# A block prepared in straight code behind the lead blocks, two selections turned earlier, and a hinted branch

## The chip, the cores and the metric

The kernel runs on one core of a Trainium2 chip. The metric is the device time of one execution in microseconds, the median over several runs. The profile is of one execution; its times count from the start of its span.

## The reference, cut to what matters

One inference step of a one-layer decoder: 256 prompt tokens and 8 times 4 sample tokens, 288 in all, of width 1024. Attention and a state-space mixer come first; behind them stands a mixture of experts, in which the change lies:

```python
logits = h @ w_router + b_router            # 288 tokens, 32 experts
top_v, top_i = top_k(logits, 4)             # 4 experts for each token
gates = softmax(top_v)
# for each expert e and the tokens that chose it:
a   = x @ w1[e] + b1[e]                     # 1024 -> 2048
mid = min(a[:, :1024], 7) * sigmoid(1.702 * min(a[:, :1024], 7)) * (clip(a[:, 1024:], -7, 7) + 1)
out += gate * (mid @ w2[e] + b2[e])         # 1024 -> 1024
```

All 32 experts are used, so all their weights (32 times 12 MB in float32) are read once.

## The kernel before

**Weights.** Each expert's weights come in 12 pieces of 1 MB: pieces 0 to 7 belong to the first product, 8 to 11 to the second. SBUF has 22 slots for pieces, used in a ring. SyncE's queue (SP) issues every piece. The first 22 are issued while attention still runs; each later one (`refill`, L527) waits until TensorE has used the piece that lies in its slot, in the order of the turns.

**Blocks.** An expert's tokens are worked on in blocks of at most 32. For a block, VectorE (DVE) compares token positions with slot numbers (`sel`), TensorE (PE) multiplies the tokens by that (`gather`, L1755), DVE copies the gathered rows from PSUM, PE transposes them (`columns`, L1792), DVE copies the columns (`xe`). Then PE adds the first bias (`first_bias`, L1802), makes the first product (L1809), transposes the gated middle (L1836), makes the second product (L1817) and adds the rows back to the tokens (`sum_back`, L1783 and L1781). For adding back it needs the selection with gates (`selg`, four copies, L1274 and L1275) turned by PE (L1841) and copied by ScalarE (ACT) into `selT`.

**Lead and loop.** Experts are served in turns. The first three blocks of the first expert are written out in straight code (`lead_blocks`, L1857 first products, L1866 second products, L1879 selections turned): the products of blocks 1 and 2 are interleaved piece by piece, so that each weight piece is used by all three. Everything after is in loops that run on PE, ACT and DVE alike (`run_experts`): first a branch (`beyond_lead`, L370) over the code for a fourth and later blocks of the first expert, which is run only if the expert has over 96 tokens; then for each of the 31 other experts three nested loops (L359 to L364) that run one pass for each block. On PE the passes of the 31 turns are written out; DVE and ACT loop over the turns. In a pass, PE also gathers the tokens of the following block. DVE's part of a pass is `next_block`: selection for this block, gating of the one before, gathered rows and columns, gated selection.

For the first block of turn 1, which follows the lead blocks, `sel`, the gathered rows and the columns are made in DVE's first pass of that loop (with the gating left out by an `If`), behind both gated selections of the lead. PE adds back lead block 0, turns selection 1, adds back block 1, turns selection 2, gathers, transposes and adds the bias, all behind the second products.

Of the kernel before, what the change touches and what calls it, by code (L numbers as in the profile page):

```python
# [124 lines left out]
def decoder_step(nc, I, O):  # L125

    with ExitStack() as ctx:
# [68 lines left out]
        sel_lead = uni[:, 6976:6976 + 2 * 3 * CAP].rearrange("p (b t s) -> p b t s", b=LEAD - 1, t=3)  # L196

# [147 lines left out]
        following_count = nc.tensor.alloc_register()  # L345

        def run_experts(eng, block_of, named=False, between=None):
# [19 lines left out]

            def beyond_lead(count):
                name = expert_at(eng, 0) if named else None
                with eng.If(count > LEAD * CAP):  # L370
                    with eng.Fori(LEAD * CAP, CHUNKS * CAP, CAP) as c:
                        with eng.If(count > c):
                            one(0, name, nc.s_assert_within(c, 0, CHUNKS * CAP - CAP, skip_runtime_bounds_check_because="the loop gives 3 to 8 times CAP"))

            if eng is nc.tensor:
                eng.reg_load(following_count, cnt[0:1, 0:1])
                beyond_lead(eng.snap(following_count, min_val=1, max_val=NTOK))
                eng.reg_load(following_count, cnt[0:1, 1:2])
                for turn in range(1, NEXP):
                    expert(turn, turn, eng.snap(following_count, min_val=1, max_val=NTOK))  # L380
                    if turn == BIAS_TURN:
                        between()
            else:
                beyond_lead(eng.value_load(cnt[0:1, 0:1], min_val=1, max_val=NTOK))
                with nc.Fori(1, NEXP, engines=[eng.engine]) as e:
                    expert(None, e, eng.value_load(cnt[0:1, bass.ds(e, 1)], min_val=1, max_val=NTOK))
# [269 lines left out]
        def _(act):  # L656
# [187 lines left out]
            selection_of(1)  # L844
# [25 lines left out]
        def _(dve):  # L870
# [418 lines left out]
            dve.wait_ge(S["cntr"], 1)  # L1289
            link(ts(nblk[:, 0, :], nblk[:, 0, :], 1.0 / CAP, ROUND, ALU.mult, ALU.add))  # L1290
# [22 lines left out]
            gating(3, 7, ps[:, 7, 0:NQ], mt_lead[2])  # L1313
            for b in (1, 2):
                dve.wait_ge(S["selT_ps"], b)
                gated_selection(first_gates, sel_lead[:, b - 1])

            def next_block(n, e, first):
# [4 lines left out]
                with dve.If(n > LEAD):  # L1323
                    gating(n)
# [8 lines left out]
            def dve_pass(n, turn, e, first):  # L1333
                next_block(n, e, first)
# [22 lines left out]
        def _(pe):  # L1357
# [420 lines left out]
            def sum_back(t, rows=y):  # L1778

                if t == 2:  # L1780
                    return mm(ps[:, 4, 0:NQ], selT[:, 2 * P:], rows, start=False, stop=True, skip_group_check=True)  # L1781
                for q in range(4):
                    ins = mm(ps[:, q, NQ * t:NQ * t + NQ], selT[quarter(q), P * t:P * t + P], rows[quarter(q), :], start=False, stop=True, skip_group_check=True)  # L1783
# [69 lines left out]
            def lead_blocks():  # L1853
# [64 lines left out]
                ins.then_inc(S["out_ps"], 1)  # L1918
                pe.wait_ge(S["mt"], 2)
# [4 lines left out]
                for k in range(8, NPIECE - 1):  # L1924
                    if k > 9:
                        second_product(1, k)
                    second_product(2, k).then_inc(S["w_used"], 1)
                second_product(1, 11).then_inc(S["out_ps"], 1)
                second_product(2, 11).then_inc(S["out_ps"], 1)
                for b, rows in enumerate((lin, sig)):  # L1930
                    pe.wait_ge(S["y"], b + 1)
                    pe.wait_ge(S["selT"], b + 1)
                    for t in range(3):
                        sum_back(t, rows)
                    selection(b + 1)
                gather(LEAD)
                gathered_columns(LEAD)
# [52 lines left out]
```

## Time and profile before

| | |
|---|---|
| median of 3 runs | 1200.01 us (1199.82 to 1200.24) |
| the profiled execution, device time | 1199.19 us |
| its span in the profile | 1197.4 us |
| TensorE busy / VectorE busy / ScalarE busy | 1075.3 / 412.7 / 153.7 us |
| mean granted TensorE clock | 0.961 of full |
| moved by DMA | 446.27 MB |
| passes of the expert loops behind the lead blocks (ACT, L849) | 48 |

A matmul in float32 is shown as two matmuls and two weight loads. PE stands for the matmuls, PEld for the weight loads; a q behind an engine's name (SPq, PEldq) means its instruction sequencer: branches, register loads, DMA issues. "Issue" as the reason of idle time means that the profile shows nothing that the engine waited for. The median stands 0.8 us above the profiled execution's time.

### The profile page before, as it was taken

To read this page: it belongs to the slowest core of one execution; us is meant where nothing else is said; L and a number is where in the kernel's file an instruction comes from. 1 tells how busy PE (TensorE), PEld (TensorE's weight loads), DVE (VectorE), ACT (ScalarE), POOL (GpSimd) and SP (SyncE) were. 2 spreads that over 40 slices of the span, in tenths; PEclk is the share of its full clock that TensorE was granted. 3 is DMA by queue.
4 is the path that set the end of the run, shared out by engine and by line. 5 is a ranking of instruction groups with operands and counts; after the bars stand their busy time and mean duration, and the time that the engine had idled before them with its cause. 6 is when DMAs were issued, how large, how long until landed. Compare 5 with 4: busy or idle time off the path is not lost.

```text
span 1197.4 us, 29647 instructions
## 1 busy us (share of the span) xinstructions
PE 1075.3 (90%) x10873; PEld 501.2 (42%) x10873; DVE 412.7 (34%) x1242; ACT 153.7 (13%) x346; POOL 81.4 (7%) x115
## 2 busy tenths in 40 slices
PE   8997899997999999899989786999889878999985
PEld 7775555533443444344434231344334323444332
DVE  5999765533232222222222111232223212222221
ACT  3213542300000000000000000000000000000001
POOL 2179400000000000000000000000000000000000
PEclk9998999999999999999998978999999989999898
DMA  8824785997999999999999999999999999999995
GB/s 216 300 90 136 284 288 228 357 370 286 390 420 419 421 420 421 420 420 417 418 420 421 419 420 420 420 407 420 420 420 413 419 420 421 415 420 420 421 420 231
DMA packets 80890, 446.27 MB, mean 373 GB/s; under 512 B 16800, under 2 KB 18144, under 8 KB 31776
## 3 DMA queue, kind: packets, MB, share of 16 engines
q1 hardware_dynamic: 80800, 445.00, 92.3%
q8 instruction: 65, 1.06, 0.4%
q14 instruction: 25, 0.20, 0.0%
HBM read 442.46 MB, written 2.51 MB: 372 GB/s over the span
## 4 chain that ended last, share of the span: by engine, by line
PE 54%; SPq 19%; DMA 18%; issue 4%; DVE 3%; ACT 2%; POOL 0%; DVEq 0%; POOLq 0%; ACTq 0%
SPq L527 17%; PE ps L1809 16%; PE ps L1817 8%; DMA tmp<-in_w_moe_dram 7%; DMA ring<-in_w_moe_dram 6%; PE ps L1405 4%; PE ps L1755 4%; PE ps L1802 3%; PE ps L1783 3%; PE ps L1677 2%; DMA x<-in_w_moe_dram 2%; DMA uni<-in_w_moe_dram 2%; PE ps L1857 2%; PE ps L1792 1%; PE ps L1781 1%
## 5 line engine op out<-in xcount | busy, mean ns | idle before, releaser
L1809 PE MATMUL ps<-ring,uni 128*32 128x512 f32 x1608 | 198.6, 619 | 38.7 <-DMA ring<-in_w_moe_dram 25.7
L1809 PEld LDWEIGHTS ps<-ring,uni 128*32 128x32 f32 x1608 | 52.7, 111 | 175.4 <-issue 111.2
L1299 DVE TENSOR_SCALAR uni<-ps 128x256 f32<-128x256 f32 x51 | 21.7, 425 | 284.9 <-PE ps L1809 275.4
L1817 PE MATMUL ps<-ring,uni 128*32 128x256 f32 x1856 | 110.3, 381 | 9.5 <-DMA ring<-in_w_moe_dram 9.5
L1329 DVE COPY uni<-ps 128x256 f32<-128x256 f32 x48 | 20.4, 425 | 201.5 <-PE ps L1792 201.5
L849 ACT ACTIVATE uni<-uni 128x256 f32<-128x256 f32 x48 | 20.0, 416 | 527.4 <-DVE uni L1299 527.4
L1755 PE MATMUL ps<-uni 128*32 128x256 f32 x1248 | 79.4, 388 | 3.2 <-DVE uni L1322 2.6
L1817 PEld LDWEIGHTS ps<-ring,uni 128*32 128x32 f32 x1856 | 56.1, 110 | 52.3 <-DMA ring<-in_w_moe_dram 14.5
L1405 PE MATMUL ps<-accT,ring 128*128 128x288 f32 x256 | 65.9, 416 | 0.6 <-issue 0.6
L1783 PE MATMUL ps<-uni 32*128 32x256 f32 x816 | 62.6, 424 | 0.7 <-ACT uni L834 0.7
L1783 PEld LDWEIGHTS ps<-uni 32*128 32x128 f32 x816 | 39.3, 197 | 49.0 <-issue 46.8
L1322 DVE TENSOR_TENSOR uni<-low,uni 128x96 f32 x48 | 12.4, 259 | 125.8 <-issue 113.6
L1405 PEld LDWEIGHTS ps<-accT,ring 128*128 128x128 f32 x256 | 48.9, 194 | 15.6 <-issue 2.4
L1802 PE MATMUL ps<-uni 32*32 32x512 f32 x416 | 54.9, 599 | 0.0
L1755 PEld LDWEIGHTS ps<-uni 128*32 128x32 f32 x1248 | 35.9, 111 | 39.8 <-issue 19.6
L1274 DVE TENSOR_TENSOR uni<-uni 128x64 f32<-128x64 f32 x204 | 44.5, 218 | 7.8 <-PE ps L1879 6.4
L1308 DVE COPY uni<-ps 128x256 f32<-128x256 f32 x51 | 21.7, 425 | 73.3 <-PE ps L1836 65.2
L1809 PE MATMUL ps<-x,uni 128*32 128x512 f32 x336 | 45.4, 606 | 1.2 <-DMA x<-in_w_moe_dram 1.2
L1809 PE MATMUL ps<-tmp,uni 128*32 128x512 f32 x256 | 36.2, 666 | 7.1 <-DMA tmp<-in_w_moe_dram 5.8
L851 ACT ACTIVATE uni<-ps 128x384 f32<-128x384 f32 x48 | 23.6, 491 | 140.1 <-PE ps L1841 140.1
L853 ACT ACTIVATE uni<-ps 128x256 f32<-128x256 f32 x48 | 18.5, 385 | 168.5 <-PE ps L1817 168.5
L1275 DVE TENSOR_TENSOR uni<-uni 32x32 f32<-32x32 f32 x204 | 37.0, 181 | 2.1
(405 smaller groups left out, 1274.7 us busy)
## 6 DMA issues: line engine op xcount, KB each, us to landing
ring<-in_w_moe_dram SPq DMA_DIRECT2D x212, 1024.0 KB, 24.7
tmp<-in_w_moe_dram SPq DMA_DIRECT2D x35, 1024.0 KB, 26.9
x<-in_w_moe_dram SPq DMA_DIRECT2D x34, 1024.0 KB, 25.9
kv_rows<-in_w_moe_dram SPq DMA_DIRECT2D x18, 1024.0 KB, 26.6
w_glu<-in_w_moe_dram SPq DMA_DIRECT2D x17, 1024.0 KB, 26.8
mixer<-in_w_moe_dram SPq DMA_DIRECT2D x17, 1024.0 KB, 26.9
uni<-in_w_moe_dram SPq DMA_DIRECT2D x17, 1024.0 KB, 25.9
accT<-in_w_moe_dram SPq DMA_DIRECT2D x17, 1024.0 KB, 23.8
```

The costliest lines, as they stand in the source:

```text
L527: sp.dma_start(slot(turn, k), piece(following[later - 1], k2)).then_inc(landed(turn, k), 16)
L851: A(selT, ps[:, 5, 0:3 * P], ACT.Copy).then_inc(S["selT"], 1)
L1274: tt(selg[:, 0:2, q, :], chosen[:, 0:2, :], gb[:, 0:2, :], ALU.mult)
L1275: ins = tt(selg[rows, 2, q, :], chosen[rows, 2, :], gb[rows, 2, :], ALU.mult)
L1405: ins = mm(ps[:, 4 + n % 2, 0:NTOK], w_in[:, c // 4, j, P * (c % 4):P * (c % 4) + P], accT[:, j, :], start=(j == 0), stop=(j == J - 1))
L1677: ins = mm(ps[:, 4 * t + 2 * a + c, :], src[:, kb, t0:t0 + P], w_out[:, 4 * a + kb, 512 * c:512 * c + 512], start=(kb == 0), stop=(kb == 3))
L1755: ins = mm(ps[quarter(q), bank, 0:NQ], chosen[:, t, :], h[:, t, NQ * q:NQ * q + NQ], start=(t == 0), stop=(t == 2), skip_group_check=True)
L1783: ins = mm(ps[:, q, NQ * t:NQ * t + NQ], selT[quarter(q), P * t:P * t + P], rows[quarter(q), :], start=False, stop=True, skip_group_check= ...
L1802: mm(hidden(q, bank), pick[quarter(q), :], b1_rows[quarter(q), :].rearrange("p (g n) -> p g n", g=2), start=True, stop=False, skip_group_c ...
L1809: ins = mm(hidden(q), xe[:, k % 2, quarter(k // 2)], slot(turn, k)[:, :, NQ * q:NQ * q + NQ], start=False, stop=(k == 7), skip_group_check ...
L1817: ins = mm(ps[quarter(q), 7, 0:NQ], mt[:, m, quarter(k - 8)], slot(turn, k)[:, m, NQ * q:NQ * q + NQ], start=(k == 8 and m == 0), stop=(k ...
L1857: ins = mm(hidden(q, 5 + b), xe_lead[b][:, k % 2, quarter(k // 2)], slot(0, k)[:, :, NQ * q:NQ * q + NQ], start=False, stop=(k == 7), skip ...
```

## The change

- PE's branch over the code for the blocks beyond 96 tokens gets a hint ("likely taken"), which is placed between the last two second products of the lead blocks. The two register loads that stood ahead of and behind the branch are made before the second products of blocks 1 and 2.
- The first block of turn 1 is prepared by DVE in straight code: its positions and gates (`next_at`) and `sel` are computed behind `lead_rows(1)`, `pick` behind the gating of the third lead block, and the rows, columns and gated selection ahead of the loops. As this block is a fourth block of expert 0 if that has over 96 tokens, and the first of expert 1 otherwise, positions, gates and `pick` are formed by arithmetic with `beyond` and `within`. In DVE's loop the whole of `next_block` now stands under `If(n > LEAD)`.
- Selection 1 is turned between second products, and copied by ACT to two buffers of its own (`selT_lead`); selection 2 is turned behind the gather. PE gathers directly behind the adding back of lead block 0.
- `expert_at` for the blocks beyond is read only within the branch.

```diff
+            def further_blocks(count):
+                name = expert_at(eng, 0) if named else None
+                with eng.Fori(LEAD * CAP, CHUNKS * CAP, CAP) as c:
...
             def beyond_lead(count):
-                name = expert_at(eng, 0) if named else None
                 with eng.If(count > LEAD * CAP):
-                    with eng.Fori(LEAD * CAP, CHUNKS * CAP, CAP) as c:
...
+                    further_blocks(count)
             if eng is nc.tensor:
-                eng.reg_load(following_count, cnt[0:1, 0:1])
-                beyond_lead(eng.snap(following_count, min_val=1, max_val=NTOK))
-                eng.reg_load(following_count, cnt[0:1, 1:2])
+                eng.br_lt(lead_count, LEAD * CAP + 1, on_true="within_lead", on_false="beyond_lead").branch_hint(lead_hint[0])
+                with nc.body("beyond_lead", valid_engines=[eng.engine]):
+                    further_blocks(eng.snap(lead_count, min_val=1, max_val=NTOK))
+                    eng.br("within_lead")
+                nc.switch_bb("within_lead")
...  ACT, between the copies of the lead blocks' second products
+                if b == 0:
+                    act.wait_ge(S["selT_ps"], 2)
+                    A(selT_lead[0][1], ps[:, 5, 0:2 * P], ACT.Copy)
+                    A(selT_lead[1][1], ps[:, 5, 2 * P:3 * P], ACT.Copy).then_inc(S["selT"], 1)
-            selection_of(1)
             selection_of(2)
...  DVE, behind lead_rows(1) and the wait for cntr
+            beyond, within = next_at[:, 0, 0:1], next_at[:, 0, 1:2]
+            link(ts(beyond, nblk[:, 0, 0:1], LEAD * CAP + (CAP - 1) / 2, None, ALU.is_gt))
+            ts(within, beyond, -1.0, 1.0, ALU.mult, ALU.add)
+            stt(next_at[:, 1, :], posm[:, 0, :], -float(LEAD * CAP), posm[:, 1, :], ALU.add, ALU.subtract)
+            link(ts(next_at[:, 3, :], gate[:, 0, :], beyond, None, ALU.mult))
+            stt(next_at[:, 2, :], next_at[:, 1, :], beyond, posm[:, 1, :], ALU.mult, ALU.add)
+            link(stt(next_at[:, 3, :], gate[:, 1, :], within, next_at[:, 3, :], ALU.mult, ALU.add))
+            dve.wait_ge(S["selg"], 2)
+            tt(sel, slot_of(P), bc(next_at[:, 2, :].unsqueeze(2), [P, 3, CAP]), ALU.is_equal).then_inc(S["sel"], 1)
...  DVE, behind gating(3)
+            link(ts(pick, two, beyond, None, ALU.mult))
+            stt(pick, one, within, pick, ALU.mult, ALU.add).then_inc(S["pick"], 1)
             for b in (1, 2):
                 dve.wait_ge(S["selT_ps"], b)
                 gated_selection(first_gates, sel_lead[:, b - 1])
+            dve.wait_ge(S["gath"], LEAD + 1)
+            dve.tensor_copy(xs, ps[:, 6, 0:NQ]).then_inc(S["xs"], 1)
+            dve.wait_ge(S["xeT_ps"], LEAD + 1)
+            dve.tensor_copy(xe, ps[:, 6, NQ:2 * NQ].rearrange("p (m c) -> p m c", c=P)).then_inc(S["xe"], 1)
+            dve.wait_ge(S["selT_ps"], LEAD)
+            gated_selection(bc(next_at[:, 3, :].unsqueeze(2), [P, 3, CAP]))
...
             def dve_pass(n, turn, e, first):
-                next_block(n, e, first)
+                with dve.If(n > LEAD):
+                    next_block(n, e, first)
...  PE, in lead_blocks behind the second products of block 0
+                pe.reg_load(lead_count, cnt[0:1, 0:1])
+                pe.reg_load(following_count, cnt[0:1, 1:2])
                 pe.wait_ge(S["mt"], 2)
                 second_product(1, 8)
                 turned(2, ps[:, 7, 0:NQ])
                 second_product(1, 9)
                 pe.wait_ge(S["mt"], 3)
-                for k in range(8, NPIECE - 1):
-                    if k > 9:
-                        second_product(1, k)
-                    second_product(2, k).then_inc(S["w_used"], 1)
+                second_product(2, 8).then_inc(S["w_used"], 1)
+                second_product(2, 9).then_inc(S["w_used"], 1)
+                second_product(1, 10)
+                pe.wait_ge(S["y"], 1)
+                selection(1)
+                second_product(2, 10).then_inc(S["w_used"], 1)
                 second_product(1, 11).then_inc(S["out_ps"], 1)
+                lead_hint.append(pe.mark_branch_hint_location())
                 second_product(2, 11).then_inc(S["out_ps"], 1)
-                for b, rows in enumerate((lin, sig)):
-                    pe.wait_ge(S["y"], b + 1)
-                    pe.wait_ge(S["selT"], b + 1)
-                    for t in range(3):
-                        sum_back(t, rows)
-                    selection(b + 1)
+                for t in range(3):
+                    sum_back(t, lin)
+                pe.wait_ge(S["y"], 2)
                 gather(LEAD)
+                pe.wait_ge(S["selT"], 2)
+                selection(2)
+                for t in range(3):
+                    sum_back(t, sig, selT_lead[0][1], selT_lead[1][1])
                 gathered_columns(LEAD)
                 first_bias()
```

## Rows read from the trace of the kernel before

**Rows 1.** Page, moved GB/s in 40 equal slices of the span.
```profile
GB/s 216 300 90 136 284 288 228 357 370 286 390 420 419 421 420 421 420 420 417 418 420 421 419 420 420 420 407 420 420 420 413 419 420 421 415 420 420 421 420 231
```

**Rows 2.** Windows: PE, PEld, DVE, ACT, POOL busy; PEclk, DMA share, GB/s.
```profile
289.00:302.00 13.00, 7.36 (x58) 2.40 (x62) 2.65 (x12) 0.00 (x0) 0.00 (x0) 0.74 0.20 62
302.00:389.00 87.00, 83.40 (x970) 36.41 (x961) 22.46 (x85) 6.46 (x15) 0.00 (x0) 1.00 1.01 420
389.00:1180.00 791.00, 711.27 (x7878) 296.40 (x7873) 190.56 (x721) 55.18 (x128) 0.00 (x0) 0.96 1.01 419
```

**Rows 3.** Timeline of SP's queue, weight pieces issued (start us, us).
```profile
257.16 14.38 SPq L527 DMA_DIRECT2D ring<-in_w_moe_dram  x8
...
281.85 0.33 SPq L527 DMA_DIRECT2D w_glu<-in_w_moe_dram  x1
299.75 0.34 SPq L527 DMA_DIRECT2D mixer<-in_w_moe_dram  x1
301.44 3.24 SPq L527 DMA_DIRECT2D ring<-in_w_moe_dram  x4
```

**Rows 4.** Timeline of PE from the last lead second product to turn 1.
```profile
281.58 1.15 PE L1783 MATMUL ps<-uni 32*128 32x256 f32 x16
282.66 0.70 PE L1781 MATMUL ps<-uni 128*128 128x256 f32 x2
283.19 0.49 PE L1879 MATMUL ps<-low,uni 128*128 128x128 f32 x3
284.36 1.15 PE L1783 MATMUL ps<-uni 32*128 32x256 f32 x16 [0.67 <-ACT uni L834]
...
289.03 1.50 PE L1755 MATMUL ps<-uni 128*32 128x256 f32 x24 [2.57 <-DVE uni L1322]
291.17 0.48 PE L1792 MATMUL ps<-low,uni 128*128 128x128 f32 x2 [0.64 <-DVE uni L1327]
291.57 1.06 PE L1802 MATMUL ps<-uni 32*32 32x512 f32 x8
297.61 1.93 PE L1809 MATMUL ps<-mixer,uni 128*32 128x512 f32 x8 [4.97 <-issue]
299.29 1.11 PE L1809 MATMUL ps<-ring,uni 128*32 128x512 f32 x4
```

**Rows 5.** Branches and register load on PE's sequencer (ns min/median/max, first and last start).
```profile
L370 PEldq COMPARE_BRANCH  x1: 3837/3837/3837, 292.0 to 292.0; - x1
...
L360 PEldq COMPARE_BRANCH  x62: 67/83/353, 296.5 to 1184.8; - x62
...
L359 PEldq COMPARE_BRANCH  x62: 73/150/242, 313.8 to 1185.2; - x62
...
L376 PEldq TENSOR_LOAD <-cnt x1: 491/491/491, 291.3 to 291.3; - x1
```

**Rows 6.** Chain of waits at the step from turn 1 to turn 2.
```profile
315.44 0.63 issue
316.07 7.07 PE ps L1809 x64
```

**Rows 7.** Timeline of DVE at the loops' first two entries.
```profile
288.71 0.26 DVE L1322 TENSOR_TENSOR uni<-low,uni 128x96 f32 x1 [3.47 <-issue]
...
297.28 0.26 DVE L1322 TENSOR_TENSOR uni<-low,uni 128x96 f32 x1 [3.75 <-issue]
```

**Rows 8.** Timeline of DVE behind lead_rows(1), and of PE.
```profile
248.29 0.18 DVE L1290 TENSOR_SCALAR nblk<-nblk 128x32 f32<-128x32 f32 x1
248.51 0.18 DVE L1291 TENSOR_SCALAR nblk<-nblk 128x32 f32<-128x32 f32 x1
...
249.30 0.42 DVE L1284 COPY uni<-ps 128x256 f32<-128x256 f32 x1
...
250.88 0.51 PE L1792 MATMUL ps<-low,uni 128*128 128x128 f32 x2
```

**Rows 9.** Timeline of ACT at the copy of lead block 1.
```profile
280.86 0.39 ACT L843 ACTIVATE uni<-ps 128x256 f32<-128x256 f32 x1 [6.01 <-PE ps L1866]
```

More of the change, by code:

```diff
@@ L196, in decoder_step @@
         sel_lead = uni[:, 6976:6976 + 2 * 3 * CAP].rearrange("p (b t s) -> p b t s", b=LEAD - 1, t=3)
+        selT_lead = [selT[:, 0:2 * P], glu_b], [selT[:, 2 * P:3 * P], uni[:, 7168:7168 + P]]
+        next_at = uni[:, 7296:7296 + 12].rearrange("p (k t) -> p k t", k=4)
         e_tmp = tmp[:, 0:2048].rearrange("p (a i t) -> p a i t", a=2, i=NI)
@@ L345, in decoder_step @@
         following_count = nc.tensor.alloc_register()
+        lead_count = nc.tensor.alloc_register()
+        lead_hint = []
         def run_experts(eng, block_of, named=False, between=None):
@@ L366, in expert @@
                                         one(turn, name, first)
+            def further_blocks(count):
+                name = expert_at(eng, 0) if named else None
+                with eng.Fori(LEAD * CAP, CHUNKS * CAP, CAP) as c:
+                    with eng.If(count > c):
+                        one(0, name, nc.s_assert_within(c, 0, CHUNKS * CAP - CAP, skip_runtime_bounds_check_because="the loop gives 3 to 8 times CAP"))
             def beyond_lead(count):
-                name = expert_at(eng, 0) if named else None
                 with eng.If(count > LEAD * CAP):
-                    with eng.Fori(LEAD * CAP, CHUNKS * CAP, CAP) as c:
-                        with eng.If(count > c):
-                            one(0, name, nc.s_assert_within(c, 0, CHUNKS * CAP - CAP, skip_runtime_bounds_check_because="the loop gives 3 to 8 times CAP"))
+                    further_blocks(count)
             if eng is nc.tensor:
-                eng.reg_load(following_count, cnt[0:1, 0:1])
-                beyond_lead(eng.snap(following_count, min_val=1, max_val=NTOK))
-                eng.reg_load(following_count, cnt[0:1, 1:2])
+                eng.br_lt(lead_count, LEAD * CAP + 1, on_true="within_lead", on_false="beyond_lead").branch_hint(lead_hint[0])
[3 more added lines that the diff above has]
+                nc.switch_bb("within_lead")
                 for turn in range(1, NEXP):
@@ L1313, in _ @@
             gating(3, 7, ps[:, 7, 0:NQ], mt_lead[2])
+            one, two = bc(stack[:, 1:2], [P, CAP]), bc(stack[:, 0:1], [P, CAP])
+            link(ts(pick, two, beyond, None, ALU.mult))
+            stt(pick, one, within, pick, ALU.mult, ALU.add).then_inc(S["pick"], 1)
             for b in (1, 2):
@@ L1322, in next_block @@
                 tt(sel, ib, pb, ALU.is_equal).then_inc(S["sel"], 1)
-                with dve.If(n > LEAD):
-                    gating(n)
+                gating(n)
                 dve.tensor_copy(pick, bc(stack[:, bass.ds(e, 1)], [P, CAP])).then_inc(S["pick"], 1)
@@ L1776, in second_biases, with sum_back @@
                 pe.wait_ge(S["comb"], 3)
-            def sum_back(t, rows=y):
+            def sum_back(t, rows=y, slots_01=selT_lead[0][0], slots_2=selT_lead[1][0]):
                 if t == 2:
-                    return mm(ps[:, 4, 0:NQ], selT[:, 2 * P:], rows, start=False, stop=True, skip_group_check=True)
+                    return mm(ps[:, 4, 0:NQ], slots_2, rows, start=False, stop=True, skip_group_check=True)
                 for q in range(4):
-                    ins = mm(ps[:, q, NQ * t:NQ * t + NQ], selT[quarter(q), P * t:P * t + P], rows[quarter(q), :], start=False, stop=True, skip_group_check=True)
+                    ins = mm(ps[:, q, NQ * t:NQ * t + NQ], slots_01[quarter(q), P * t:P * t + P], rows[quarter(q), :], start=False, stop=True, skip_group_check=True)
                 return ins
```

## The prediction, made before the change was timed

> **What bounds the kernel now.** I read the throughput in slices first, because a reader who starts with the busy shares is misled: TensorE is busy 90% of the span and yet does not set the end. From 330 us almost to the last slice the DMA moves about 420 GB/s [rows 1], and the windows say the same at 302 to 389 (420) and 389 to 1180 (419) [rows 2]. That is its ceiling here: no slice of the span is more than 1 GB/s above 420. In that long stretch TensorE is busy 711.27 of 791 us, so 80 us of it are idle. What sets the end is therefore the stream of weight pieces: 1 MB at 420 GB/s is 2.5 us a piece, and a microsecond in which the stream stands still is a microsecond at the end.
>
> So the question is where the stream stands still. The windows show one place that the change can reach: from 289 to 302 only 62 GB/s are moved [rows 2], which is a loss of 13 x (1 - 62/420) = 11.1 us. SP's queue shows why: the last slot that the lead blocks free is refilled at 281.85, the next refill comes at 299.75 and the one after at 301.44 [rows 3]. All 22 slots were full and nobody freed one. The slot of 299.75 is that of piece 0's place in turn 1, freed by the first eight matmuls of L1809, which start at 297.61 [rows 4]. From there on slots come free faster than pieces arrive (7.07 us for eight pieces [rows 6]), so the stream never waits like this again, and the moment of that first release carries through to the end.
>
> Last I read TensorE's timeline between its last lead second product and that matmul. It waits four times: 0.67 for ACT's copy of a turned selection, 2.57 for DVE's `sel`, 0.64 for DVE's copy of the gathered rows, and 4.97 for nothing that the profile shows [rows 4]. Together 8.85 us. The 2.57 comes from the entry of DVE's loops, 3.47 us of loop instructions ahead of `sel` [rows 7]. The 4.97 is mostly one instruction: the branch over the unused code on TensorE's sequencer takes 3.84 us, while the loops' 62 branches at L359 and 62 at L360 never take over 0.35 [rows 5]. A branch that is 3.5 us longer than all its like was waiting for instructions.
>
> **The change, part by part.**
>
> *The three data waits.* `sel` for the coming block is now made some 40 us earlier, and the gather stands right behind the adding back of block 0, so the 2.57 goes. The copy of the rows then has selection 2 and the adding back of block 1 as cover: 0.49, 1.15 and 0.70 of matmuls [rows 4] against about 0.6 of waiting; the 0.64 goes too. Selection 1 is turned before the last three second products, so its copy has about 2.6 us of them as cover, and the 0.67 goes. If one of these covers were gone, its own wait would come back and no more. Saved: 0.67 + 2.57 + 0.64 = 3.9.
>
> *Seams.* Where two groups of matmuls abut, the next starts a little before the drawn end of the one before (281.58 + 1.15 = 282.73, next start 282.66 [rows 4]). Three seams with a wait become seams without one, at about 0.1 each: 0.3 saved.
>
> *The hinted branch and the register loads.* Before, the first register load runs at 291.3, so the sequencer was through with the first bias by then, 1.3 us before its matmuls end at 292.63 [rows 4, 5]. From the branch's end at 295.8 to the first matmul at 297.61 are 1.8 us, some 0.4 of them a second load, so about 1.4 is loop entry. With the target at hand and no loads there, the branch should cost what its like cost, 0.08 to 0.15 [rows 5], and 1.4 + 0.1 + 0.1 less the 1.3 of lead leaves 0.3; at the step from turn 1 to turn 2 the same sort of entry leaves 0.63 [rows 6]. I take 0.4, between 0 and 0.63. Saved: 4.97 - 0.4 = 4.6. The hint stands about 7 us ahead of the branch, more than the 3.84 that it must hide. [...] No row of before can show a hint.
>
> *The register loads in their new place.* Two loads of at most 0.49 [rows 5] stand ahead of a second product. Bounds: nothing, if the sequencer's lead of 1.3 covers them, and 0.98 if nothing does. I take 0.2, near the lower end, because that lead is measured and the loads are shorter than it.
>
> *VectorE's new work behind lead_rows(1).* Three linked small instructions at the pace of 0.22 (248.29 to 248.51 [rows 8]), three unlinked at about 0.15, and one comparison of 0.26 [rows 7] make about 1.4 us ahead of the copy that ran at 249.30 to 249.72. It moves to about 251.1, while TensorE's transposes that need it started at 250.88 [rows 8]: 0.2 us late, with 0 and 1.4 as bounds (all hidden, nothing hidden). SP's wait for the block counts, computed behind it, ends 1.4 later, but its next refill waits for TensorE until 257.16 [rows 3], so that stays hidden. A late lead block also frees its slots late; that moves the dry point of the stream with it and cancels.
>
> *Hidden elsewhere.* `pick` (two short instructions) delays a gated selection that TensorE wants more than 1 us later. ACT gets two copies for one in a stretch where it had been idle 6.01 us [rows 9]. Turning selection 1 early adds 0.33 to 0.49 ahead of the last two slot releases of the lead, with some 8 us of pieces still under way. In the loops, DVE passes once through an empty turn: two entries of 3.47 and 3.75 [rows 7] behind its last gated selection (about 289.6) put the next `sel` at 296.8, and TensorE asks for it at about 297.3. Were it 2 us later, the stream would not feel it, because by then seven slots, 17 us of pieces, are free.
>
> [...]
>
> *Sum.* 3.9 + 0.3 + 4.6 + 0.8 - 0.2 - 0.2 = 9.2 us. The first release moves from 299.75 to about 290.5, just as the stream runs dry, and the standstill shrinks from 11.1 to about 1.9 us. It is made on the execution of 1199.2 us, which becomes 1190.0; the median is 0.8 higher, so 1190.8 us.
>
> **The rivals.**
>
> 1. *The hint brings nothing, the straight code does.* The branch still takes 3.84 and TensorE starts after a gap of about 4.0 instead of 0.4: 3.6 less, and perhaps the 0.8 of the clock: gain 4.8 to 5.6, about 1194.8 us. For it: nothing in this trace shows a hint at work. Against: the wait is one fetch, and 7 us lie ahead of it.
> 2. *The hint drives out code that is still needed.* The adding back and the gather follow the hint, and if the announced page displaces theirs, a second wait of 3.84, less about 1 of sequencer lead, stands there besides the first: a gain of about 2, near 1198 us. [...] Against it stand the loops: a pass, of which the 64 matmuls of L1809 are only a part [rows 6], is jumped back over in at most 0.24 us at L359 [rows 5], so more than the current piece of code is kept.
> 3. *The gain is given back.* If TensorE were late for a later slot, the stream would stand still there. Against: with 80 us of idle TensorE up to 1180, and 419 against 420 GB/s, there are under 2 us of such standstill; they move along with everything. It would give 1198 to 1200 us.
> 4. *Slower: loop code loses its place.* The inserted instructions shift all later code of TensorE. If a pass then had to fetch at its jumps, each miss would cost 3.84. TensorE's 80 us of idle time and the 9 gained take 23 misses; from there on it is slower, and with one for each of the 48 passes, 184 us, the end would come near 1295 us. Against: the shift is a few instructions, and 124 loop branches without one miss [rows 5] do not look like luck of position.
>
> **How the numbers follow.** The forecast gets 0.70, rival 1 0.17, rival 2 0.05, rival 3 0.04, rival 4 0.04. A measurement of this kernel can tell about 0.2%, 2.4 us, from no change. The forecast, rival 1 and part of rival 2 lie beyond that: faster 0.89; the rest of rival 2 and rival 3: same 0.07; slower 0.04. The forecast's own range is 1189.4 to 1192: with no gap at the branch and no slips the gain is 10.0, 0.6 beyond that is scatter of the runs, and with the slips at 1.0 it is 8. The range runs on to take in rival 1, to 1195.6.
>
> **What would show it.** In the profile after: the standstill between 289 and 302 shrinks to about 2 us and the first refill of turn 1 is issued near 290.5; the branch at the end of the lead takes about 0.1 instead of 3.84; L1809 starts near 289.2 at full clock with a gap of about 0.4; the gather stands directly behind L1781; from 302 on the DMA moves 420 as before, everything some 9 us earlier. I am wrong if the branch still takes microseconds, if a new wait opens between 282 and 289, or if the stream shows new gaps behind 302.

## The result, and the profile after

The changed kernel takes 1190.19 us (median of 5 runs, 1188.33 to 1197.66) against 1200.24 (1199.82 to 1200.90) for the kernel before beside it: the ratio is 0.9923, 95% interval 0.9907 to 0.9940. Three later groups of runs of the same program gave medians of 1188.93, 1191.24 and 1190.64. The forecast was 1190.8.

The profiled execution of the changed kernel happens to be the slowest of its five, 1197.66 us. Before it is compared with anything, a reader should look at where it is late. The timeline of SP's queue has the first refill of the lead and the first of turn 1 (start us, us):

```profile
265.24 14.38 SPq L536 DMA_DIRECT2D ring<-in_w_moe_dram  x8
...
298.11 0.34 SPq L536 DMA_DIRECT2D mixer<-in_w_moe_dram  x1
```

The lead's first refill stands at 265.24, where [rows 3] have 257.16. These 8 us are lost ahead of anything that the change touches: TensorE is 3.7 us late by 230 (L1730 starts at 230.00, the same line, L1700 in the kernel before, at 226.31), and 8.1 us by the second group of the lead's first products (L1887 at 253.55, L1857 before at 245.46). In between it ran for a time at a lower clock; the windows of this execution (columns as in [rows 2]) show a granted clock of 0.58 at 240 to 252:

```profile
240.00:252.00 12.00, 11.39 (x84) 4.16 (x84) 7.62 (x41) 1.74 (x3) 0.00 (x0) 0.58 1.01 424
```

In the kernel before the same window has 1.00 and 132 matmuls:

```profile
240.00:252.00 12.00, 11.91 (x132) 4.60 (x136) 6.84 (x33) 1.74 (x3) 0.00 (x0) 1.00 1.01 419
```

So I read the change from another execution of the same program, e1_after_again (1189.21 us, span 1187.4), whose lead begins at 256.97. Its throughput in slices, from the page:

```profile
GB/s 224 290 96 133 279 302 211 355 380 384 419 421 419 421 420 421 420 418 421 418 421 419 420 420 420 405 418 419 421 420 410 420 420 421 417 421 420 421 419 227
```

The dip of [rows 1], 286 in the tenth slice, is gone. The windows of e1_after_again:

```profile
289.00:302.00 13.00, 11.96 (x143) 5.12 (x139) 3.22 (x11) 0.91 (x2) 0.00 (x0) 1.00 0.90 370
302.00:389.00 87.00, 81.43 (x965) 36.09 (x957) 22.46 (x85) 6.45 (x15) 0.00 (x0) 1.00 1.01 420
```

From 289 to 302 there are 370 GB/s instead of 62 [rows 2], which is a standstill of 13 x (1 - 370/420) = 1.55 us instead of 11.1. From 302 on the stream moves 420 as before. SP's queue in e1_after_again:

```profile
256.97 14.38 SPq L536 DMA_DIRECT2D ring<-in_w_moe_dram  x8
...
282.27 0.33 SPq L536 DMA_DIRECT2D w_glu<-in_w_moe_dram  x1
289.83 0.34 SPq L536 DMA_DIRECT2D mixer<-in_w_moe_dram  x1
290.67 2.90 SPq L536 DMA_DIRECT2D ring<-in_w_moe_dram  x4
```

From the first refill of the lead to the first of turn 1 are 32.86 us; before they were 299.75 - 257.16 = 42.59 [rows 3]. TensorE's timeline of e1_after_again shows what went (start us, us, [idle before <- releaser]):

```profile
278.80 0.55 PE L1909 MATMUL ps<-low,uni 128*128 128x128 f32 x3
279.28 1.07 PE L1896 MATMUL ps<-tmp,uni 128*32 128x256 f32 x16
...
282.00 1.15 PE L1813 MATMUL ps<-uni 32*128 32x256 f32 x16
283.08 0.70 PE L1811 MATMUL ps<-uni 128*128 128x256 f32 x2
283.71 1.50 PE L1785 MATMUL ps<-uni 128*32 128x256 f32 x24
285.14 0.55 PE L1909 MATMUL ps<-low,uni 128*128 128x128 f32 x3
285.62 1.15 PE L1813 MATMUL ps<-uni 32*128 32x256 f32 x16
286.70 0.70 PE L1811 MATMUL ps<-uni 128*128 128x256 f32 x2
287.23 0.39 PE L1822 MATMUL ps<-low,uni 128*128 128x128 f32 x2
287.55 1.06 PE L1832 MATMUL ps<-uni 32*32 32x512 f32 x8
288.54 1.07 PE L1839 MATMUL ps<-mixer,uni 128*32 128x512 f32 x8
289.43 3.62 PE L1839 MATMUL ps<-ring,uni 128*32 128x512 f32 x32
...
297.65 1.50 PE L1785 MATMUL ps<-uni 128*32 128x256 f32 x24 [0.95 <-DVE uni L1352]
```

From the first adding back (L1813) to the first product (L1839) no row has a wait; the four of [rows 4] are gone. The branch of e1_after_again, which stands in L383 now, on TensorE's sequencer (columns as in [rows 5]):

```profile
L383 PEldq COMPARE_BRANCH  x1: 493/493/493, 286.5 to 286.5; - x1
```

### The profile page after: what moved, and what is told of

It is laid out like the page before. It is cut to its first block, busy times and chain, and to the rows that moved or that the text cites. A ratio compares the mean times of both kernels' runs of the same rounds, so it can differ in the third digit from the quotient of the medians.

```text
span 1195.9 us, 29693 instructions
## 1 busy us (share of the span) xinstructions
PE 1076.3 (90%) x10873; PEld 499.2 (42%) x10873; DVE 413.0 (35%) x1249; ACT 153.6 (13%) x347; POOL 78.6 (7%) x115
## 3 DMA queue, kind: packets, MB, share of 16 engines
q8 instruction: 64, 1.05, 0.4%
## 4 chain that ended last, share of the span: by engine, by line
PE 55%; DMA 18%; SPq 17%; issue 3%; DVE 3%; ACT 2%; DVEq 1%; POOL 0%; POOLq 0%; ACTq 0%
PE ps L1839 17%; SPq L536 15%; PE ps L1847 9%; DMA ring<-in_w_moe_dram 8%; DMA tmp<-in_w_moe_dram 5%; DMA uni<-in_w_moe_dram 5%; PE ps L1785 4%; PE ps L1435 3%; PE ps L1832 3%; PE ps L1813 3%; PE ps L1707 2%; PE ps L1887 2%; PE ps L1822 1%; PE ps L1811 1%; PE ps L1866 1%
## 5 line engine op out<-in xcount | busy, mean ns | idle before, releaser
L1839 PE MATMUL ps<-ring,uni 128*32 128x512 f32 x1608 | 196.9, 615 | 38.5 <-DMA ring<-in_w_moe_dram 26.7
L1839 PEld LDWEIGHTS ps<-ring,uni 128*32 128x32 f32 x1608 | 52.2, 111 | 173.9 <-issue 109.1
L1320 DVE TENSOR_SCALAR uni<-ps 128x256 f32<-128x256 f32 x51 | 21.6, 424 | 273.5 <-PE ps L1839 264.0
L1785 PE MATMUL ps<-uni 128*32 128x256 f32 x1248 | 80.3, 391 | 1.6 <-DVE uni L1352 0.9
L1435 PE MATMUL ps<-accT,ring 128*128 128x288 f32 x256 | 65.9, 417 | 0.6 <-issue 0.6
L1813 PE MATMUL ps<-uni 32*128 32x256 f32 x816 | 61.0, 415 | 0.0
L1813 PEld LDWEIGHTS ps<-uni 32*128 32x128 f32 x816 | 38.3, 192 | 46.6 <-issue 45.1
L1785 PEld LDWEIGHTS ps<-uni 128*32 128x32 f32 x1248 | 36.2, 111 | 38.7 <-issue 19.8
L1839 PE MATMUL ps<-x,uni 128*32 128x512 f32 x336 | 45.3, 605 | 1.3 <-DMA x<-in_w_moe_dram 1.3
L1839 PE MATMUL ps<-tmp,uni 128*32 128x512 f32 x256 | 34.3, 634 | 7.2 <-DMA tmp<-in_w_moe_dram 5.8
## 6 DMA issues: line engine op xcount, KB each, us to landing
tmp<-in_w_moe_dram SPq DMA_DIRECT2D x35, 1024.0 KB, 26.9
kv_rows<-in_w_moe_dram SPq DMA_DIRECT2D x18, 1024.0 KB, 26.6
w_glu<-in_w_moe_dram SPq DMA_DIRECT2D x17, 1024.0 KB, 26.6
```

Of the source, the lines that this page charges most:

```text
L1435: ins = mm(ps[:, 4 + n % 2, 0:NTOK], w_in[:, c // 4, j, P * (c % 4):P * (c % 4) + P], accT[:, j, :], start=(j == 0), stop=(j == J - 1))
L1785: ins = mm(ps[quarter(q), bank, 0:NQ], chosen[:, t, :], h[:, t, NQ * q:NQ * q + NQ], start=(t == 0), stop=(t == 2), skip_group_check=True)
L1813: ins = mm(ps[:, q, NQ * t:NQ * t + NQ], slots_01[quarter(q), P * t:P * t + P], rows[quarter(q), :], start=False, stop=True, skip_group_ch ...
L1839: ins = mm(hidden(q), xe[:, k % 2, quarter(k // 2)], slot(turn, k)[:, :, NQ * q:NQ * q + NQ], start=False, stop=(k == 7), skip_group_check ...
```

## The experiments

All edits are made on the changed kernel, except in e3_hint_alone. "Distance" is the way from the first refill of the lead to the first refill of turn 1, read in each profile from the same two lines of SP's queue as above. "Gap" is TensorE's idle time ahead of the first product of turn 1. "Rest" is the execution's own time less the moment of that refill.

| kernel | profiled execution | lead refill | refill of turn 1 | distance | rest | branch | gap |
|---|---|---|---|---|---|---|---|
| before | 1199.19 | 257.16 | 299.75 | 42.59 | 899.44 | 3.84 | 4.97 |
| after | 1197.66 | 265.24 | 298.11 | 32.87 | 899.55 | 0.50 | 0 |
| e1_after_again | 1189.21 | 256.97 | 289.83 | 32.86 | 899.38 | 0.49 | 0 |
| e2_no_hint | 1196.96 | 258.88 | 297.42 | 38.54 | 899.54 | 5.46 | 4.74 |
| e3_hint_alone | 1193.36 | 256.49 | 293.79 | 37.30 | 899.57 | 0.40 | 0.55 |
| e4_gather_four | 1194.76 | 257.01 | 295.29 | 38.28 | 899.47 | 2.16 | 1.47 |
| e5_after_third | 1191.26 | 258.93 | 291.79 | 32.86 | 899.47 | 0.49 | 0 |
| e6_later_sum | 1192.14 | 259.87 | 292.61 | 32.74 | 899.53 | 0.50 | 0.64 |
| e7_hint_behind_gather | 1196.47 | 257.36 | 296.58 | 39.22 | 899.89 | 6.13 | 5.44 |
| e8_page_shift | 1190.99 | 258.73 | 291.60 | 32.87 | 899.39 | 0.49 | 0 |
| e9_warm_0 | 1193.66 | 258.56 | 294.04 | 35.48 | 899.62 | 2.87 | 2.18 |
| e10_warm_41 | 1198.55 | 260.37 | 298.92 | 38.55 | 899.63 | 5.43 | 4.76 |
| e11_early_hint | 1187.91 | 255.90 | 288.76 | 32.86 | 899.15 | 0.49 | 0 |
| e12_early_hint_warm_41 | 1203.45 | 263.57 | 303.32 | 39.75 | 900.13 | 6.64 | 5.96 |

Two columns carry most of what follows. The rest is 899.2 to 900.1 us in all fourteen, though the refill moves over 14.6 us: a microsecond of the first release is a microsecond at the end. And the distance of an unchanged program repeats within 0.01 us (32.86, 32.86, 32.87, 32.87), while its time scatters by several microseconds with the lead refill (256.97 to 265.24). The distance therefore measures an edit far better than one time does.

**e1_after_again**: the changed kernel as it is.

> The changed kernel unaltered, for a profile of a typical execution. The profiled execution of the change took 1197.66 us where its other four runs took 1188.33 to 1190.33. If the 8 us belong to that execution (the first freed slot of the lead is refilled at 265.24 us there, at 257.16 before), a typical one refills it at 257.2 +- 1 and issues the first refill of turn 1 at about 290, near 1190 us in all. If the change itself makes the lead late, the first refill of the lead stands near 265 again.

Median 1188.93 us (4 runs, 1188.66 to 1189.21) against 1200.43, ratio 0.9907 (0.9893 to 0.9921). The profile is the one shown above. The 1197.66 of the first profile was no property of the program.

**e2_no_hint**: the straight code without the hint.

```diff
-                ....branch_hint(lead_hint[0])
...
-                lead_hint.append(pe.mark_branch_hint_location())
```

> The changed kernel without the hint alone. If the hint is what shortens the branch: the branch takes 3.8 us again, TensorE stands still for 3.5 to 4 us ahead of turn 1, and the time rises by 3.4 to 4.4 us (with half clock after the wait by up to 0.8 more), to 1193.5 to 1195. Rival, the branch is short because the code around it was reordered: within 0.5 us of the changed kernel.

Median 1196.67 us (6 runs, 1194.58 to 1198.46), ratio 0.9972 (0.9960 to 0.9984), so more was lost than expected. The branch and TensorE's timeline in e2_no_hint:

```profile
L383 PEldq COMPARE_BRANCH  x1: 5455/5455/5455, 288.4 to 288.4; - x1
```

```profile
289.47 1.06 PE L1832 MATMUL ps<-uni 32*32 32x512 f32 x8
295.27 1.93 PE L1839 MATMUL ps<-mixer,uni 128*32 128x512 f32 x8 [4.74 <-issue]
```

The distance is 38.54: without the hint 5.68 us of the 9.73 are lost and 4.05 kept. The branch takes 5.46 us, not the 3.84 of [rows 5]. The windows around it in e2_no_hint:

```profile
288.00:290.00 2.00, 2.00 (x28) 1.11 (x20) 0.42 (x1) 0.13 (x1) 0.00 (x0) 1.00 0.98 410
290.00:292.00 2.00, 0.53 (x8) 0.00 (x0) 1.45 (x9) 0.00 (x0) 0.00 (x0) 1.00 0.91 377
```

and in the kernel before, whose branch ran at 292.0:

```profile
290.00:292.00 2.00, 1.36 (x18) 0.51 (x14) 0.74 (x2) 0.00 (x0) 0.00 (x0) 1.00 0.20 82
292.00:294.00 2.00, 0.63 (x8) 0.00 (x0) 1.47 (x9) 0.00 (x0) 0.00 (x0) 1.00 0.07 20
```

Before, the branch came when the stream had run dry, 20 to 82 GB/s; here it comes while weight pieces move at 377 to 410. The 6.13 of e7_hint_behind_gather (397 GB/s at 288 to 290, within its branch) and the 6.64 of e12_early_hint_warm_41 (426 at 294 to 296) go the same way. That is a correlation; whether a fetch of code queues behind weight pieces was not tried by itself. When the packets started in each run is shown behind e12_early_hint_warm_41.

The fetches can be counted. The pages of e1_after_again and then of e2_no_hint have one instruction queue that moves 16 KB a packet (packets, MB, share of 16 engines' span; 1.05 MB / 64 is 16 KB):

```profile
q8 instruction: 64, 1.05, 0.4%
```

```profile
q8 instruction: 65, 1.06, 0.4%
```

What one such packet holds is called a block of code below. In e1_after_again q8 moves one packet between 283.5 and 284.5, over 2 us ahead of the branch at 286.5, and one between 289 and 290.5. In e2_no_hint it moves three: between 284.5 and 286, between 290.5 and 292, and between 294 and 296, the last two behind the branch's start at 288.4. So a packet ahead of the branch is there without the hint too, and shows nothing by itself; what differs is the packet within the branch. Which code a packet holds the trace doesn't say. What it shows of the hint is its effect: with it the branch takes 0.49, without it 5.46.

**e3_hint_alone**: the kernel before with the hint and the early register loads, and nothing else of the change.

```diff
+                eng.br_lt(lead_count, LEAD * CAP + 1, ...).branch_hint(lead_hint[0])
...
+                pe.reg_load(lead_count, cnt[0:1, 0:1])
+                pe.reg_load(following_count, cnt[0:1, 1:2])
...
+                lead_hint.append(pe.mark_branch_hint_location())
```

> The kernel before with the hinted branch and the two earlier register loads alone; selections and the first block of turn 1 stay as they were. If the gain adds up from independent terms: the 4.97 us of standstill ahead of turn 1 shrink to 0 to 0.6, the other three waits (3.9 us) stay, and it is 4.4 to 5.8 us faster than before, near 1195. Rival, the straight code is needed for the hint to pay (or the other way): under 2 us faster.

Median 1193.59 us (6 runs, 1193.04 to 1198.36), ratio 0.9955 (0.9941 to 0.9970). TensorE's timeline and branch in e3_hint_alone:

```profile
288.35 1.50 PE L1762 MATMUL ps<-uni 128*32 128x256 f32 x24 [2.56 <-DVE uni L1329]
290.49 0.48 PE L1799 MATMUL ps<-low,uni 128*128 128x128 f32 x2 [0.64 <-DVE uni L1334]
...
292.51 1.07 PE L1816 MATMUL ps<-mixer,uni 128*32 128x512 f32 x8 [0.55 <-issue]
```

```profile
L381 PEldq COMPARE_BRANCH  x1: 403/403/403, 290.6 to 290.6; - x1
```

The data waits of [rows 4] stand as they were, 2.56 and 0.64; only the last one falls, from 4.97 to 0.55, and the first eight matmuls run at the full clock (1.07 instead of 1.93; granted 1.00 at 292 to 294). The distance falls by 5.29 us. With 4.05 for the straight code alone that makes 9.34 of the 9.73 found together: two edits, nearly independent.

**e4_gather_four**: 72 more matmuls of work ahead of turn 1, to see whether TensorE's time there is time at the end, or is given back by the stream (rival 3). The gather of the coming block is done four times over.

```diff
-                for t in range(3):
+                for t in list(range(3)) * times:
...
-                gather(LEAD)
+                gather(LEAD, times=4)
```

> The changed kernel with the gather of the first block of turn 1 made four times over in place (same values), some 72 more matmuls, 4.3 us of TensorE time ahead of the first release of turn 1. If a microsecond of that release is a microsecond at the end: 4.0 to 4.6 us slower than the changed kernel, near 1194.5. Rival, TensorE's idle time in the later stretch (some 80 us) takes it up: within 0.5 us of the changed kernel.

Median 1196.40 us (12 runs, 1193.35 to 1206.13), ratio 0.9977 (0.9959 to 0.9995). TensorE's timeline and branch in e4_gather_four:

```profile
283.76 5.39 PE L1785 MATMUL ps<-uni 128*32 128x256 f32 x96
...
294.01 1.06 PE L1839 MATMUL ps<-mixer,uni 128*32 128x512 f32 x8 [1.47 <-issue]
```

```profile
L383 PEldq COMPARE_BRANCH  x1: 2157/2157/2157, 290.4 to 290.4; - x1
```

The gather took 3.89 us more, and in this longer code the branch takes 2.16 us and leaves a gap of 1.47. Distance +5.42, profiled execution +5.55 against e1_after_again: one for one. That is above the expected 4.0 to 4.6, because the branch got longer as well. Rival 3 falls. The medians differ by 7.5, with a scatter of 13 us; the profiled execution has its lead refill at 257.01, and where the slower ones lost their time no trace shows.

**e5_after_third and e8_page_shift**: e5_after_third is the changed kernel again, beside e6_later_sum. e8_page_shift was to shift TensorE's code by 172 register moves behind the warm-up loop; none of them is in the trace, and its instruction packets stand where those of e1_after_again do (26.6 and 26.9 us behind the lead refill), so it is the changed kernel once more.

```diff
+            for place in range(172):
+                pe.reg_mov(lead_count, place)
```

> The changed kernel once more, to stand beside the next three on the same chip: 1188.5 to 1190.5 us, first refill of turn 1 about 32.9 us behind the first refill of the lead (256.97 and 289.83 us in the profile of its last run).

> [...] If the hint's own lead counts: 0.5 us or less and no change.

e5_after_third: 1191.24 us (6 runs, 1189.58 to 1192.55), ratio 0.9920 (0.9899 to 0.9940), 0.7 above what was expected, with the expected distance. e8_page_shift: 1190.64 us (4 runs, 1189.68 to 1190.99), ratio 0.9913 (0.9887 to 0.9939). On the shift of code it says nothing.

**e6_later_sum**: the adding back of lead block 1 moved out of the lead into the first pass of turn 1, to free the first slot sooner. The edit also holds 56 register moves, which like those of e8_page_shift left nothing in the trace.

```diff
+                    if k == 1 and turn < 2:
+                        with pe.If(n < LEAD + 1):
+                            for t in range(3):
+                                sum_back(t, sig, selT_lead[0][1], selT_lead[1][1])
...
-                for t in range(3):
-                    sum_back(t, sig, selT_lead[0][1], selT_lead[1][1])
```

> [...] If TensorE's chain to the first release still sets the stream's restart: 1.5 us earlier release, the remaining standstill of the stream (1.55 us at 289 to 302) shrinks to 0.2 or less, and the kernel is 1.0 to 1.6 us faster than the changed one. Rival, the remaining standstill is the latency of the first piece itself: under 0.4 us.

Median 1190.41 us (6 runs, 1189.14 to 1192.14), ratio 0.9912 (0.9892 to 0.9933); beside it e5_after_third 1191.24, so no difference that the ranges let stand. TensorE's timeline in e6_later_sum:

```profile
289.22 0.47 PE L1824 MATMUL ps<-low,uni 128*128 128x128 f32 x2 [0.63 <-ACT uni L843]
...
291.33 1.06 PE L1841 MATMUL ps<-mixer,uni 128*32 128x512 f32 x8 [0.64 <-issue]
```

The expected gain missed: the distance fell by 0.12 us only. The 1.8 us of matmuls that were moved had been cover for two things at once, ACT's copy ahead of the transposes (now a wait of 0.63) and the entry to turn 1 (now a gap of 0.64). Work off the path can still be what hides a wait.

The last five runs ask where the hint must stand.

**e7_hint_behind_gather**: the hint later, right behind the gather.

```diff
-                lead_hint.append(pe.mark_branch_hint_location())
                 second_product(2, 11).then_inc(S["out_ps"], 1)
...
                 gather(LEAD)
+                lead_hint.append(pe.mark_branch_hint_location())
```

> [...] If the hint itself starts the fetch: the target is there about 2.4 us after it and the branch takes 0.3 to 1.0 us, near 1189.5.

Median 1194.89 us (8 runs, 1193.06 to 1200.07), ratio 0.9959 (0.9941 to 0.9977). Its branch:

```profile
L383 PEldq COMPARE_BRANCH  x1: 6132/6132/6132, 286.9 to 286.9; - x1
```

So late a hint is worth nothing: the branch takes 6.13 where it takes 5.46 without one, and the distance, 39.22, is that of e2_no_hint and 0.68 more.

**e9_warm_0** and **e10_warm_41**: the 20 warm-up matmuls at the start of the program left out, or 21 more of them. The traces show the 20 as 40 matmuls and 40 weight loads (L1392 in e1_after_again), none in e9_warm_0 and 82 of each in e10_warm_41, so 80 instructions less and 84 more ahead of all later code. The start of TensorE's work shifts with it, but the distance leaves that out; on the lead the edit is meant to act by the position of TensorE's later code.

```diff
-            for _ in range(WARM):
+            for _ in range(0):
```

```diff
-            for _ in range(WARM):
+            for _ in range(WARM + 21):
```

> [...] If the hint's own lead of 6.7 us is what counts: 0.5 us.

> [...] If the hint's own lead counts: 0.5 us and 32.9.

The branch of e9_warm_0, then that of e10_warm_41:

```profile
L383 PEldq COMPARE_BRANCH  x1: 2867/2867/2867, 288.1 to 288.1; - x1
```

```profile
L383 PEldq COMPARE_BRANCH  x1: 5425/5425/5425, 289.9 to 289.9; - x1
```

Single times, 1193.66 and 1198.55 us, beside 1200.71 for the kernel before. With the hint at the same instruction, the distance is 35.48 and 38.55 instead of 32.86: the place of the code counts as much as that of the hint. The fetches do move with the code: the instruction packet that starts 26.9 us behind the lead refill in e1_after_again (at 283.9) starts 30.0 behind it in e9_warm_0 (at 288.5) and 21.6 in e10_warm_41 (at 282.0). Both branches take far more than the 0.5 that was expected if the hint's own lead counts, 2.87 and 5.43, and the 38.55 is not the 32.9.

**e11_early_hint**: the hint ahead of all second products of the lead, those of block 0 too. **e12_early_hint_warm_41**: the same, with the 21 more warm-up matmuls.

```diff
                 pe.wait_ge(S["selT"], 1)
+                lead_hint.append(pe.mark_branch_hint_location())
                 for k in range(8, NPIECE):
...
-                lead_hint.append(pe.mark_branch_hint_location())
                 second_product(2, 11).then_inc(S["out_ps"], 1)
```

> [...] If a hint is kept until the block with its branch is entered: the branch takes 0.5 us and the distance of the two refills stays 32.9 us. If it acts on the next fetch whatever that is, or is lost with it: a wait of 2 to 5 us at the branch or ahead of it.

> The early hint (ahead of all second products of the lead) with the 41 warming matmuls that made the changed kernel's hint useless (branch 5.43 us, refills 38.55 us apart). If a hint is kept until the block with its branch is entered, wherever that is: the branch takes 0.1 to 0.6 us and the first refills of lead and turn 1 are 32.9 us apart again. If the 21 more warming matmuls spoil the branch for another reason: 5 us and 38.5.

The branch of e11_early_hint, then that of e12_early_hint_warm_41:

```profile
L383 PEldq COMPARE_BRANCH  x1: 493/493/493, 285.4 to 285.4; - x1
```

```profile
L383 PEldq COMPARE_BRANCH  x1: 6637/6637/6637, 293.1 to 293.1; - x1
```

Single times, 1187.91 and 1203.45 us, beside 1200.71 and 1200.49 for the kernel before. The 1187.91 is no better version: its distance is 32.86 like the changed kernel's, and its lead began 1 us earlier than that of e1_after_again. The 1203.45 has a late lead (263.57) besides its branch.

The traces show what the long branches wait for. These are all profiles whose branch takes over 2 us, with the one packet of q8 that is under way during it (us). Start and length of the branch are those of the COMPARE_BRANCH rows above and of [rows 5]; the packet's start is that of the window of 0.1 us in which the DMA view counts it, and behind the window stands the view's q8 line (packets, MB, share of 16 engines in the window; 60% are 0.96 us for one packet):

| kernel | branch starts | packet starts | branch ends | window | q8 in it |
|---|---|---|---|---|---|
| before | 292.0 | 293.0 | 295.8 | 292.9:293.0 | 1, 0.02, 87.4% |
| e2_no_hint | 288.4 | 291.4 | 293.9 | 291.4:291.5 | 1, 0.02, 65.9% |
| e4_gather_four | 290.4 | 290.1 | 292.6 | 290.1:290.2 | 1, 0.02, 60.8% |
| e7_hint_behind_gather | 286.9 | 290.6 | 293.0 | 290.5:290.6 | 1, 0.02, 57.9% |
| e9_warm_0 | 288.1 | 288.5 | 291.0 | 288.5:288.6 | 1, 0.02, 58.8% |
| e10_warm_41 | 289.9 | 292.9 | 295.3 | 292.9:293.0 | 1, 0.02, 59.6% |
| e12_early_hint_warm_41 | 293.1 | 297.3 | 299.7 | 297.2:297.3 | 1, 0.02, 61.8% |

So the packet is under way for 0.93 to 1.05 us, 1.40 in the kernel before. The branch ends 2.4 to 2.5 us behind the packet's start, and 2.8 in the kernel before; during the branches of 0.5 us or less no packet is under way (in e1_after_again they start at 283.9 and 289.5, the branch runs from 286.5 to 287.0; in e3_hint_alone 283.6 and 291.8, 290.6 to 291.0; in e11_early_hint 282.0 and 290.1, 285.4 to 285.9). So the long branches waited for a fetch, and what differs among them is when the packet starts. Without a hint that works it starts 1.0 us behind the branch's start in the kernel before, where the stream was dry, and 3.0 to 4.2 in the other four, about when the weight pieces run out (57 GB/s at 292 to 293 in e2_no_hint, 57 at 297 to 298 in e12_early_hint_warm_41). In e4_gather_four and e9_warm_0 it starts about when the branch does, in e9_warm_0 while 426 GB/s move (288 to 289). So a full stream does not hold every packet back. When a packet is asked for, and whether it queues behind weight pieces, the trace doesn't show.

My guess ahead of these five runs was that a hint counts only if TensorE passes it before it enters the block of code that holds the branch, and that the branch is free only if this entry lies long enough ahead. No trace shows when a block is entered, so this was never shown, and e12_early_hint_warm_41 speaks against it: there the hint stands ahead of all second products of the lead, and the branch still takes 6.64. Measured is that the branch takes 0.49 in e1_after_again, whose packet starts 2.6 us ahead of it, and 2.16 and 2.87 in e4 and e9, which have theirs within 0.4 us of the branch's start. And 21 more warm-up matmuls made the hint useless at either place (5.43 and 6.64), in one execution each; why is open.

## Why the prediction was right, and where it was not

The size and the mechanism of the wait held; several steps on the way did not, and the largest term came out by luck of position (below). The distance fell by 9.73 us against a predicted 9.2; the two profiled executions differ by 1199.19 - 1189.21 = 9.98, which is 9.73, 0.19 of an earlier lead and 0.06 of rest. Term by term, from the profile of e1_after_again against [rows 3, 4]:

| term | predicted | measured | from |
|---|---|---|---|
| three data waits | 3.9 | 3.88 | no wait left in the rows above |
| branch | 4.6 | 4.97 | gap 0 instead of 0.4 |
| seams | 0.3 | 0.16 | adding back to first product: 16.03 less 8.85 of waits is 7.18; now 6.54, and 0.48 of selection 1 moved away |
| clock | 0.8 | 0.85 | first product to release: 297.61 to 299.75 is 2.14; now 288.54 to 289.83, 1.29 |
| register loads | -0.2 | 0 | lead refill to the second product behind them: 16.83 in both |
| DVE's work behind lead_rows(1) | -0.2 | 0 | lies ahead of the lead refill; the transposes there do not wait |
| selection 1 between second products | 0 | -0.13 | lead refill to adding back: 24.42; now 25.03, 0.48 of it selection 1 itself |
| sum | 9.2 | 9.73 | |

- **The bound** (the stream of weights, the first release carries through): right. The rest of 899.2 to 900.1 us in all fourteen profiles shows it, and e4_gather_four tried it from the other side. Rival 3 is out.
- **The data waits and their covers**: right. e2_no_hint has them gone without the hint, e3_hint_alone has them standing with it. One wait was not thought of, TensorE's for ACT's copy of selection 2 ahead of the transposes; the adding back of block 1 covered it as well, as e6_later_sum shows with 0.63.
- **The hinted branch**: right in what it gave, wrong in its parts. The branch itself takes 0.49, not the 0.08 to 0.15 of its like, and it costs nothing, because it starts at 286.5 and is over before the bias' matmuls begin at 287.55. My gap of 0.4 assumed too little lead of the sequencer: the branch starts 2.1 us before the bias' matmuls end (288.61), where I counted 1.3.
- **The reason for the hint** ("about 7 us ahead of the branch, more than the 3.84 that it must hide") was incomplete. Neither number decided: without the hint the price in this place is 5.46, and hints that stand much further ahead fail when the code is shifted (6.64 in e12_early_hint_warm_41). That the hint worked where it stood hung on the position of the code, which no view of the kernel before shows: over half of the gain, 5.68 of 9.73 us, was luck in this sense.
- **Rival 1** was mis-sized for that reason: it was given 3.6 and up to 0.8 of clock, at most 4.4 together, and e2_no_hint measured 5.68 of distance. By it the median would have been about 1196.5 instead of 1194.8, and e2_no_hint measured 1196.67; the range ended at 1195.6, short of this rival.
- **The clock**: its 0.8 in the sum was my estimate, and no run shows this term by itself. In its place the runs show the granted clock around the first eight matmuls of turn 1. In the kernel before it falls to 0.50 in the gap of 4.97 and is 0.50 still while they run, for 1.93 us [rows 4]; in e1_after_again, with no gap, it is 1.00 and they take 1.07. In e2_no_hint they take 1.93 at 0.50 behind a gap of 4.74, in e3_hint_alone 1.07 at 1.00 behind one of 0.55. Windows of the kernel before, then of e1_after_again (columns as in [rows 2]):

```profile
293.00:294.00 1.00, 0.00 (x0) 0.00 (x0) 0.51 (x3) 0.00 (x0) 0.00 (x0) 1.00 0.00 0
295.00:296.00 1.00, 0.00 (x0) 0.00 (x0) 0.00 (x0) 0.00 (x0) 0.00 (x0) 0.50 0.00 0
298.00:299.00 1.00, 1.00 (x8) 0.22 (x4) 0.00 (x0) 0.00 (x0) 0.00 (x0) 0.50 0.00 0
```

```profile
288.00:289.00 1.00, 1.00 (x13) 0.16 (x9) 0.94 (x6) 0.00 (x0) 0.00 (x0) 1.00 1.07 451
289.00:290.00 1.00, 1.00 (x16) 0.39 (x12) 0.60 (x3) 0.00 (x0) 0.00 (x0) 1.00 0.63 254
```

- **Rival 2** did not show: the adding back and the gather behind the hint have no wait in the rows above. Neither did rival 4: the rest of e9, e10 and e12, with their shifted code, is at most 0.75 us above that of e1_after_again.
- **The slips**: DVE's work behind lead_rows(1) was to come 0.2 late, the register loads to cost 0.2; both came out at nothing, the bound "all hidden". DVE's new work took 1.15 us (248.10 to 249.25) instead of 1.4, and its copy ends at 250.64, just ahead of the transposes. The second product behind the register loads starts as far behind the lead refill as before: 273.99 - 257.16 and 273.80 - 256.97 are both 16.83. The 0.13 that were lost came elsewhere, where selection 1 now breaks the row of second products; the sum had that at nothing. In e1_after_again, then in the kernel before:

```profile
250.22 0.42 DVE L1296 COPY uni<-ps 128x256 f32<-128x256 f32 x1
250.69 0.51 PE L1822 MATMUL ps<-low,uni 128*128 128x128 f32 x2
273.80 1.05 PE L1896 MATMUL ps<-kv_rows,uni 128*32 128x256 f32 x16
```

```profile
273.99 1.05 PE L1866 MATMUL ps<-kv_rows,uni 128*32 128x256 f32 x16
```

- **DVE's next sel** was to be 0.5 us ahead of TensorE. TensorE waits 0.95 for it instead (L1785 at 297.65): the two loop entries took 7.69 instead of 7.22, and TensorE came at 296.70 instead of 297.3. The cover named for that case held: the stream moves 420 from 302 on and the rest is no longer than before.

## What to carry to other kernels

When a stream of transfers sets the end, find the one place where it stands still, and count only what brings its next release forward; the distance between two releases in the profile measures an edit to hundredths where the whole time scatters by microseconds. A branch on TensorE that takes microseconds where its like take a tenth was, in all seven profiles here that have one (2.16 to 6.64 us), waiting for an instruction packet, and a hint hid that wait whole (0.49 instead of 5.46); but look in the profile after every later edit, since here 21 more matmuls at the start of the program undid it (5.43). Before moving work off the critical stretch, ask what it covers there.

## What the runs showed of the hardware that was not expected

- The hinted branch took 0.40 to 0.50 us where the hint worked, and 5.43 to 6.64 where it didn't, with 2.16 and 2.87 between; unhinted it took 5.46, and 3.84 with the stream dry [rows 5].
- A long branch ended 2.4 to 2.8 us behind the start of a packet on the instruction queue in all seven profiles that have one; with weight pieces under way and no hint that worked, that packet started 3.0 to 4.2 us behind the branch.
- 21 more warm-up matmuls at the start of the program, hundreds of microseconds earlier, cost 5.69 us of distance at the branch (38.55 against 32.86); none at all cost 2.62. The instruction packets stand elsewhere in both, so the position of the code is the likely way; one execution each.
- The moment at which the lead begins varies from 255.9 to 265.2 us between the fourteen profiles; in the latest of them the granted clock was 0.58 instead of 1.00 in a window of 12 us ahead of it, around which 4.4 of its 8.1 us were lost.
